# Both gate spreads of an up-projection body placed ahead of its first block

**Profile.** The page is one execution under the profiler, slowest core; times in us unless marked ns, Lnnn a source line. Parts: engine busy times, 40 slices in busy tenths (PEclk is TensorE's granted clock), DMA queues, the critical chain, the costliest instruction groups (busy, mean ns, idle before and its releaser), DMA issues.

```text
span 3194.8 us, 60302 instructions
## 1 busy us (share of the span) xinstructions
PE 3146.2 (98%) x20120; PEld 2807.7 (88%) x20120; DVE 2375.2 (74%) x3975; ACT 1590.6 (50%) x2284; POOL 542.2 (17%) x447
## 2 busy tenths in 40 slices
PE   8999999999999999999999999999999999999997
PEld 8898899999889998899878888888998888888886
DVE  6676577599788987799999776445778878655556
ACT  5764545433444345433444457655767444344442
POOL 1050058100000000000000005886110000000000
PEclk9999999999999999999999999999999999999999
DMA  6435555666887668866655884565666877755444
GB/s 214 151 107 191 184 165 181 209 215 209 278 287 239 210 228 285 293 213 209 202 177 181 294 289 150 188 194 188 182 183 202 302 268 254 248 190 188 149 134 157
DMA packets 183327, 669.88 MB, mean 210 GB/s; under 512 B 21312, under 2 KB 21552, under 8 KB 181664
## 3 DMA queue, kind: packets, MB, share of 16 engines
q1 hardware_dynamic: 150128, 545.91, 50.7%
q0 software_dynamic: 33072, 122.29, 12.5%
HBM read 665.92 MB, written 2.19 MB: 209 GB/s over the span
## 4 chain that ended last, share of the span: by engine, by line
PE 89%; DVE 6%; ACT 3%; issue 2%; DVEq 0%; POOL 0%; ACTq 0%; POOLq 0%
PE PS L588 11%; PE PS L590 10%; PE PS L589 10%; PE PS L602 9%; PE PS L1021 7%; PE PS L1023 7%; PE PS L1025 7%; PE PS L603 5%; PE PS L744 2%; PE PS L746 2%; PE PS L745 2%; PE PS L1195 2%; PE PS L1197 2%; PE PS L1199 2%; PE PS L989 1%
## 5 line engine op out<-in xcount | busy, mean ns | idle before, releaser
L1367 ACT ACTIVATE w_hi<-raw 128x1024 fp32r<-128x1024 f32 x1032 | 1091.7, 1059 | 1313.6 <-PE PS L590 570.7
L1981 DVE TENSOR_TENSOR w_lo<-raw,w_hi 128x1024 fp32r<-128x1024 f32 x872 | 1065.1, 1224 | 539.5 <-ACT w_hi L1367 534.0
L588 PE MATMUL PS<-xt,w_hi 128*128 128x256 f32 x2944 | 849.9, 289 | 4.4 <-DVEq L2114 3.2
L589 PE MATMUL PS<-xt,w_hi 128*128 128x256 f32 x2944 | 832.7, 283 | 0.0
L590 PE MATMUL PS<-xt,w_lo 128*128 128x256 f32 x2944 | 832.5, 283 | 0.0
L588 PEld LDWEIGHTS PS<-xt,w_hi 128*128 128x128 f32 x2944 | 563.9, 192 | 13.7 <-issue 12.0
L602 PE MATMUL PS<-xt,w_hi 128*128 128x512 f32 x1560 | 561.7, 402 | 8.7 <-DVE xt L2027 4.6
L589 PEld LDWEIGHTS PS<-xt,w_hi 128*128 128x128 f32 x2944 | 564.5, 192 | 0.4
L590 PEld LDWEIGHTS PS<-xt,w_lo 128*128 128x128 f32 x2944 | 564.1, 192 | 0.0
L603 PE MATMUL PS<-xt,w_lo 128*128 128x256 f32 x1560 | 437.9, 281 | 0.0
L497 POOL TENSOR_TENSOR w_lo<-raw,w_hi 128x1024 fp32r<-128x1024 f32 x160 | 387.5, 2439 | 291.9 <-ACT w_hi L1367 222.1
(11 more groups left out here) (440 smaller groups left out, 3853.5 us busy)
## 6 DMA issues: line engine op xcount, KB each, us to landing
raw<-in_u_emb SPq DMA_DIRECT2D x256, 512.0 KB, 3.6
raw<-in_v_emb SPq DMA_DIRECT2D x256, 512.0 KB, 4.4
ada<-in_ada_w POOLq DMA_DIRECT2D x144, 512.0 KB, 5.6
raw<-in_xbc SPq DMA_DIRECT2D x96, 512.0 KB, 3.5
raw<-in_z SPq DMA_DIRECT2D x80, 512.0 KB, 4.5
raw<-in_q SPq DMA_DIRECT2D x64, 512.0 KB, 3.5
raw<-in_a_out SPq DMA_DIRECT2D x64, 512.0 KB, 4.4
raw<-in_k SPq DMA_DIRECT2D x48, 512.0 KB, 5.6
```

Source lines behind the costliest of these rows:

```text
L588: pe.matmul(o, w_h, x_h, start=start, stop=False, skip_group_check=True)
L589: pe.matmul(o, w_h, x_l, start=False, stop=False, skip_group_check=True)
L1367: act.activation(w_hi[:, u, :], raw[:, u, :], ACT.Copy).then_inc(hi_done, 1)
L1981: dve.tensor_tensor(w_lo[:, u, :], raw[:, u, :], w_hi[:, u, :].bitcast(F32), ALU.subtract)\
```

**Timings so far.**

| | before |
|---|---|
| median of 3 runs | 3196.1 us (3194.76 to 3198.87) |
| the profiled execution, its own time | 3196.48 us |
| its span in the trace | 3194.8 us |
| TensorE matmul busy | 3146.2 us, 98% |
| TensorE weight load busy | 2807.7 us, 88% |
| VectorE busy | 2375.2 us, 74% |
| ScalarE busy | 1590.6 us, 50% |
| GpSimd busy | 542.2 us, 17% |
| mean granted TensorE clock | 0.996 of full speed |
| DMA | 210 GB/s in the mean |

**Computes.**

```python
def expert_chunk(args):
    xc, ic, gc = args                      # tokens, expert numbers, gates
    uc = u_emb[ic]
    act = jax.nn.gelu(jnp.einsum('cd,ced->ce', xc, uc))
    vc = v_emb[ic]
    return jnp.einsum('ce,ced->cd', (gc * act).astype(vc.dtype), vc)
```

**Modification.** TensorE's order within a body of the three later up stages becomes: spread group 0, spread group 1, block 0, block 1. It was: spread group 0, block 0, spread group 1, block 1. Every wait stands with the operation that it belongs to; VectorE, ScalarE, GpSimd and the DMA queues keep their orders. In the first body of a stage the wait for the earlier down sums (`peer_added`), which belongs to the spread of group 1, moves with it ahead of block 0.

```diff
                 def spread_body(j, added=0):
                     for b in range(2):
                         if b and added:
                             pe.wait_ge(sem("peer_added"), added)
                         spread_parts(2 * j + b, n_before, b, 2 + 2 * b)
+                    for b in range(2):
                         pe.wait_ge(act_free, 2 * j + (ACT_BLOCKS[up] + b + 1))
                         block_product(up, j, b, PS[:, b, 0:S])
```

**Estimate beforehand.** TensorE was taken to set the pace in the three later up stages; 119 us of recurring waits in 45 bodies and 3 us in first bodies, on top of the kernel before, gave 3318 us, range 3298 to 3338.

**After the run.** New time over old: 1.0568, so slower.

The changed kernel takes 3377.7 us (median of 4 runs, 3375.84 to 3378.77) against 3195.55 us (median of 4 runs of the kernel before): a ratio of 1.0568, 95% interval 1.0555 to 1.0581, or 182 us more. A slowdown was forecast, but one of 122 us, to 3318 us and at most 3338 us; 60 us more were measured.

A forecast was written before the change was run, and what follows sets the result against it.

The forecast's parts named there:

- The ring: Bodies 1 to 15 of three later up stages: a dependence loop of about 15.0 us against 12.35, 119 us in all.
- the link of 3.49 us: One part of the loop of dependences: from TensorE's spread to ScalarE's cast of tile 0 of the next body, 3.49 us.
- the first bodies: First bodies of the second and third of the three later up stages: earlier wait for the down sums, 3 us for both.
- The way to the other side: VectorE, released earlier by paired spreads, applies each group before the next body's head; only saved switches remain: 3192 us, faster 0.01.
- the switch that a pair saves: TensorE, each body: at most one switch between gate and weight matmuls saved, a few tenths of a microsecond.

**Why the prediction was right in kind and wrong in size.**

The main cause of the slowdown is that the second gate group of a body now waits at the body's head for VectorE to apply the same group of the body before, which stands late in VectorE's order. That wait recurs in 45 bodies and holds 114.3 us in the trace, and the matmuls behind it took some 50 us longer, at the lower clock; with VectorE alone reordered, so that it handles both groups early, and TensorE's paired spreads kept, the kernel fell from 3377.7 to 3208.0 us.

- **The ring: right.** The prediction added up a body's loop of dependences (VectorE's low part, the keys and the applying, TensorE's spread and first tile, ScalarE's cast) from the rows of before, and found 15.0 us against 12.35 us, 45 times, 119 us in all. The trace after shows 15.0 us wherever the clock was full, and some 2.5 us of wait each time. With the wait filled by spare products, matmuls whose result nobody reads, the kernel still took 3331.5 us: a busy TensorE does not shorten the ring.
- **The failed step: the link of 3.49 us from TensorE's spread to ScalarE's cast.** It was taken from rows in which TensorE had run without a gap, at a granted clock of 1.00, and the prediction had no term for a lower clock. Behind an idle wait of 2.56 us the link was 4.99 us: the trace shows some 16 matmuls 0.21 us apart in place of 0.12, which is 1.5 us, and 30 of the 42 steps from one wait to the next are longer by that much. TensorE was busy 3200.0 us in place of 3146.2 with the same instructions, and these 53.8 us are most of the 60 us that the forecast missed. That idling caused it is shown: with 2.4 us of each wait filled by spare products the mean clock went from 0.978 to 0.995 and the time from 3377.7 to 3331.5 us, although TensorE's order and the time from first to second spread (3.08 us) were the same.
- **It could have been read before.** In the three stages the kernel before had no such waits, but elsewhere in the same trace TensorE waited 2.99 us (until 54.40) and 3.15 us (until 2770.82), and the granted clock of the 5 us behind each wait was 0.66.
- **What the Trainium skill says of this.** The Trainium skill's page "TensorE: Matmul & The Clock Gate", section "HAM oscillation — how this bites in real kernels", describes a matmul loop that waits for data in each of its turns, longer than here, and begins each turn at the lower clock. The trace here agrees in part: 30 of 42 bodies took the loss, but 12 behind equal waits did not, and most of those that did began at the full clock and fell within 1.7 us.
- **A term mis-sized: the first bodies.** The prediction put the earlier wait for the down sums in two first bodies at 3 us, without a working; it was 11.6 us in the trace. Before, a block of some 5.8 us ran while VectorE added those sums; now the wait stands in front of it, and TensorE idles 6.3 us in each of the two. With only the first bodies put back in the old order 12.9 us returned, and TensorE was busy 2.9 us less.
- **The way to the other side: real, but it takes another change.** The prediction named VectorE applying each group before the next body's head, for 3192 us. VectorE's order was not part of the change, and the 45 waits show that the applying did not come earlier by itself. With that order edited and the first bodies put back, the kernel with paired spreads took 3193.0 us, a ratio of 0.9993 to the kernel before (0.9983 to 1.0003): harmless, and no gain that can be told. The prediction put the switch that a pair saves at a few tenths of a microsecond at most; with VectorE reordered a body took 12.28 us in place of 12.35, so it is some 0.07 us.

The sum is then 114 us of waiting in the ring, 12 us in the first bodies and 54 us of longer matmuls, 180 of 182 us. Among the other waits of TensorE, four on one line of the kernel, outside the three stages, came to 5.5 us in place of 3.5; that the change caused this is not shown.

**What to carry to other kernels.**

Before an operation is moved ahead on one engine, find what releases it, and where that stands in the releasing engine's order: here the producer had to be moved along, and then the move was free. When a new wait puts gaps of microseconds into a TensorE that ran without them, price the matmuls behind each gap at the lower clock too, as a separate term with its own chance. The rows of a stage without gaps can't show it; look for gaps of like length elsewhere in the same trace. Where such a wait can't be avoided, spare matmuls can keep the clock up: here filling half of the wait was enough, 3330.5 us in place of 3377.7.

**What the runs showed of the hardware that was not expected.**

- The clock fell behind the wait, not always at the same place. In the body at 1092.52 the spread and the matmuls up to 1093.78 ran at the usual pace, and the slower ones began at about 1094.0, some 1.5 us after TensorE had resumed. In the other bodies that lost clock the slower pace began from a few tenths of a microsecond to 1.7 us after the wait's end; at 1592.07 the spread itself was already longer, 0.67 us in place of 0.52:

```profile
1592.07 0.67 PE L989 MATMUL PS<-hot_gate,hot 128*128 128x96 bf16 x8 [2.56 <-DVE hid L2462]
1592.52 0.56 PE L588 MATMUL PS<-xt,w_hi 128*128 128x256 f32 x1
```

- Equal waits were not followed by equal clocks. With some 2.5 us idle in every body the steps went 16.5, 16.5, 15.0 us over and over in the first of the three stages; in the other two stages some rounds had 16.5 three times and then 15.0. What decides which body keeps the full clock was not found out. With 1.3 us idle in every body the kernel took 3330.5 us, as with the waits filled (3331.5 us).
